# A different order at the begin of local attention: scores ahead of the last tile's copy and sums, the GLU weight split later, the first group's lag and state products ahead of the first pair's transposes

### Which function is being tuned?

```python
h = _rms(x, norm1_w) * (1 + sc1) + sh1
proj = h @ w_in
u, q, k, v = split(proj)                     # 512 | 512 (8 heads) | 128 (2 heads) | 128
# S5: y = C s + D u with the scan s[t] = A s[t-1] + B u[t]
z = gelu(y)
y_ssm = z * sigmoid(z @ w_glu + b_glu)
q, k = _rms(q, q_norm_w), _rms(k, k_norm_w)  # per head
logits = q @ k_band.T * HEAD_DIM ** -0.5 + bias   # blocks of 128 queries, bands of 256 keys
m = max(max(logits), sink); p = exp(logits - m)
y_attn = (p / (sum(p) + exp(sink - m))) @ v_band
x = x + g1 * (concat(_rms(y_ssm), _rms(y_attn)) @ w_out)
# then a gated feed-forward with a convolution of width 3
```

### What does the change do?

Scores of pairs 0 and 1 are issued before the sums of the last two tiles; pair 0 no longer waits until banks 0 and 1 are free, as its scores go to banks 4 and 5. Tile 7 is copied out by ACT and not by DVE, and ACT takes the logarithm and exponential of its sums after pair 0's exponentials. DVE does the rest of the GLU weights after pair 2's work and not ahead of the first head scaling. The lag and state products of group 0 stand ahead of pair 0's transposes; those of groups 1, 2, 3 move to pairs 2, 5, 8 (lags) and 3, 6, 10 (states), and the outputs to pairs 0, 4, 7, 11.

```diff
@@ -2043,7 +2043,7 @@
         wide_bank = (k.bank[2],) + 4 * (k.bank[3],)
         HEADS2 = (8, 4, 5, 6, 7)
         PAIRS = 16
-        LAGS_AT, STATES_AT, OUTPUT_AT = (2, 5, 8, 11), (3, 6, 9, 12), (4, 7, 10, 13)
+        LAGS_AT, STATES_AT, OUTPUT_AT = (2, 5, 8), (3, 6, 10), (0, 4, 7, 11)
         SPIN_AT = (1, 3, 5, 7, 9)
         g_heads2 = pr("g_heads2")
 
@@ -2210,16 +2210,19 @@
             first_tile(IN2 + 4, 6, k.bank[0])
             act.wait_ge(evac2a, 5)
             square(3)
-            act.wait_ge(evac2v, 5)
+            act.wait_ge(k.w_used, IN2 + 5)
+            act.activation(proj2[:, 7, :], k.bank[1][:, :], ACT.Copy).then_inc(evac2a, 1)
+            act.wait_ge(evac2a, 6)
             square(4)
-            act.wait_ge(h2_sum, 5)
-            act.activation(root_b[0:64, :], k.bank[7][0:64, :], ACT.Ln, bias=eps_col[0:64, 0:1],
-                           scale=1.0 / HD).then_inc(h2_root, 1)
-            act.wait_ge(h2_root, 2)
-            act.activation(root_b[0:64, :], root_b[0:64, :], ACT.Exp, scale=-0.5).then_inc(h2_inv, 1)
             for p in range(PAIRS + 1):
                 if p < PAIRS:
                     exps(p)
+                if p == 0:
+                    act.wait_ge(h2_sum, 5)
+                    act.activation(root_b[0:64, :], k.bank[7][0:64, :], ACT.Ln, bias=eps_col[0:64, 0:1],
+                                   scale=1.0 / HD).then_inc(h2_root, 1)
+                    act.wait_ge(h2_root, 2)
+                    act.activation(root_b[0:64, :], root_b[0:64, :], ACT.Exp, scale=-0.5).then_inc(h2_inv, 1)
                 if p == PAIRS - 1:
                     act.preload_act_table_set("gelu_apprx_tanh_and_others")
                 if p >= 1:
@@ -2358,7 +2361,6 @@
                 spin_back(0, part)
             for part in range(3):
                 spin_back(1, part)
-            next_rest(GLU)
             scale_head2(0)
             dve.wait_ge(h2_scaled, 1)
             dve.wait_ge(rel_out, 16)
@@ -2367,9 +2369,7 @@
             scale_head2(1)
             dve.wait_ge(rel_in, 16)
             chain.link(dve.tensor_copy(bias2[:, :, 256], pr("sinks")))
-            second_tile(IN2 + 4, 7)
-            dve.wait_ge(evac2a, 5)
-            dve.wait_ge(evac2v, 5)
+            dve.wait_ge(evac2a, 6)
             for b in (0, 1):
                 dve.memset(k.bank[b][:, 256:257], 0.0).then_inc(l_zero, 1)
             bias(0)
@@ -2383,6 +2383,8 @@
                     e = 3 + SPIN_AT.index(p)
                     for part in range(3 * (e % 2), 3 * (e % 2) + 3):
                         spin_back(e // 2, part)
+                if p == 2:
+                    next_rest(GLU)
                 if p == 8:
                     next_rest(OUT2)
                 if p in OUTPUT_AT:
@@ -2534,14 +2536,17 @@
             wide2(0)
             wide2(1)
             features(IN2 + 4, 1, range(6, KT)).then_inc(k.w_used, 1)
+            pe.wait_ge(h2_done, 2)
+            pe.wait_ge(h2_scaled, 2)
+            pe.wait_ge(l_zero, 2)
+            scores(0)
+            pe.wait_ge(l_zero, 4)
+            scores(1)
             pe.wait_ge(h2_root, 1)
             for m in range(3, 5):
                 sums2(m, 2)
-            pe.wait_ge(h2_done, 2)
-            pe.wait_ge(h2_scaled, 2)
-            pe.wait_ge(l_zero, 4)
-            scores(0)
-            scores(1)
+            lags(0)
+            from_states(0)
             for p in range(PAIRS):
                 if p == 2:
                     pe.wait_ge(h2_scaled, 3)
@@ -2556,9 +2561,9 @@
                 if p and p % NT == 0:
                     values(p // NT - 1)
                 if p in LAGS_AT:
-                    lags(LAGS_AT.index(p))
+                    lags(1 + LAGS_AT.index(p))
                 if p in STATES_AT:
-                    from_states(STATES_AT.index(p))
+                    from_states(1 + STATES_AT.index(p))
                 if p == 1:
                     pe.wait_ge(h2_root, 2)
                 turn(p)
```

### What did one profiled run look like?

How to read it: one execution, slowest core, us unless ns; L and a number is a source line. 1 busy time by engine, 2 the same in 40 slices (tenths; PEclk the granted TensorE clock), 3 DMA queues, 4 the chain that set the end, 5 groups by cost and what they waited for, 6 DMA issues and landing times. The chain is left out here.

```text
span 1257.3 us, 14738 instructions
## 1 busy us (share of the span) xinstructions
PE 1210.5 (96%) x5909; PEld 943.5 (75%) x5909; DVE 776.1 (62%) x1275; ACT 483.8 (38%) x739; POOL 62.2 (5%) x76
## 2 busy tenths in 40 slices
PE   7999998899999999999998998789899999999998
PEld 6786666478778788878886875468688888888887
DVE  6536675756777776866866586656655543455542
ACT  6244545734322211222365324573444422333320
POOL 0000000013000000000021000024000000000000
PEclk9999999999999999999999997889899999999999
DMA  9311111223466577262235610002022223222222
GB/s 357 128 59 67 35 68 34 101 104 106 146 223 221 170 261 248 79 203 89 81 123 137 240 53 26 34 34 101 34 101 101 80 93 113 101 101 101 69 92 90
DMA packets 31884, 144.67 MB, mean 115 GB/s; under 512 B 3303, under 2 KB 9672, under 8 KB 22600
## 3 DMA queue, kind: packets, MB, share of 16 engines
q1 hardware_dynamic: 31816, 143.73, 33.3%
HBM read 136.90 MB, written 6.82 MB: 114 GB/s over the span
## 5 line engine op out<-in xcount | busy, mean ns | idle before, releaser
L133 PE MATMUL bank<-xhi_ffn,w_hi_part 128*128 128x512 f32 x704 | 278.5, 396 | 4.4 <-DVE xlo_ffn L233 4.4
L134 PE MATMUL bank<-xlo_ffn,w_hi_part 128*128 128x512 f32 x704 | 276.1, 392 | 0.0
L121 ACT ACTIVATE w_hi_part<-w_raw 128x2048 fp32r<-128x2048 f32 (+1 forms) x95 | 164.0, 1727 | 289.7 <-PE bank L135 287.9
L135 PE MATMUL bank<-xhi_ffn,w_lo_part 128*128 128x512 f32 x704 | 275.1, 391 | 0.0
L127 DVE TENSOR_TENSOR w_lo_part<-w_raw,w_hi_part 128x2048 fp32r<-128x2048 f32 (+1 forms) x95 | 195.4, 2057 | 94.9 <-ACT w_hi_part L121 91.7
L133 PEld LDWEIGHTS bank<-xhi_ffn,w_hi_part 128*128 128x128 f32 x704 | 132.8, 189 | 35.2 <-issue 6.6
L135 PEld LDWEIGHTS bank<-xhi_ffn,w_lo_part 128*128 128x128 f32 x704 | 132.8, 189 | 30.6
L134 PEld LDWEIGHTS bank<-xlo_ffn,w_hi_part 128*128 128x128 f32 x704 | 132.5, 188 | 28.4 <-issue 0.2
L361 DVE SCALAR_TENSOR_TENSOR squares<-bank,param,squares 128x511 f32<-128x511 f32 x88 | 63.9, 747 | 85.4 <-ACT squares L344 83.8
L133 PE MATMUL bank<-hhi,w_hi_part 128*128 128x512 f32 x240 | 94.5, 394 | 0.7 <-DVE w_lo_part L127 0.7
L133 PE MATMUL bank<-hhi_half,w_hi_part 128*128 128x512 f32 x240 | 94.1, 392 | 0.0
(11 more groups left out here) (357 smaller groups left out, 1803.9 us busy)
## 6 DMA issues: line engine op xcount, KB each, us to landing
mod_w<-in_w_mod SPq DMA_DIRECT2D x32, 768.0 KB, 4.3
w_raw<-in_w_gu SPq DMA_DIRECT2D x22, 1024.0 KB, 6.4
w_raw<-in_w_down SPq DMA_DIRECT2D x32, 704.0 KB, 4.1
w_raw<-in_w_up SPq DMA_DIRECT2D x22, 1024.0 KB, 4.8
w_raw<-in_w_in_f SPq DMA_DIRECT2D x8, 1024.0 KB, 5.2
w_raw<-in_w_out SPq DMA_DIRECT2D x8, 1024.0 KB, 4.9
w_raw<-in_w_in SPq DMA_DIRECT2D x5, 1024.0 KB, 5.1
x<-in_x SPq DMA_DIRECT2D x8, 256.0 KB, 5.7
```

Source lines behind the costliest of these rows:

```text
L121: act.activation(k.whi[:, slot, 0:width], k.raw[:, slot, 0:width], ACT.Copy).then_inc(k.w_hi, 1)
L133: pe.matmul(out, whi, xhi, start=first, stop=False)
L134: pe.matmul(out, whi, xlo, start=False, stop=False)
L135: return pe.matmul(out, wlo, xhi, start=False, stop=last)
```

### How long did it take before?

| what | value |
|---|---|
| PE busy over the span | 1210.5 us (96%) |
| DVE busy | 776.1 us (62%) |
| ACT busy | 483.8 us (38%) |
| chain that ended last | PE lines 133, 134, 135: 11% each |
| 752.50 to 757.80: PE busy, DVE busy, granted clock | 2.26 us, 2.77 us, 0.84 |
| 757.80 to 777.00: PE busy, DVE busy, granted clock | 17.73 us, 12.14 us, 0.69 |
| 777.00 to 801.00: PE busy, DVE busy, granted clock | 20.06 us, 21.59 us, 0.99 |
| 801.00 to 823.00: PE busy, DVE busy, granted clock | 15.47 us, 8.32 us, 0.73 |

### What was expected?

The prediction saw the PE idle before the first scores, then VectorE and PE alternating over the 16 pairs. Its terms were put together at 5 to 7 us at best; 5.5 off 1259.7 gave 1254.2 us, range 1250.5 to 1258.5.

### What happened to the run time?

About level: a run takes 0.25% less time than it did.

The kernel after takes 1256.63 us (median of 20 runs, 1252.17 to 1260.43), the kernel before 1259.53 us over 20 runs. The ratio is 0.9975, with a 95% interval of 0.9966 to 0.9985: about 3 us are gained where 5.5 us were forecast, and the time lies inside the forecast range.

What follows compares the result with a forecast made beforehand.

Steps and rivals of the forecast that it cites:

- the scores start about 5 us earlier: Begin of local attention, second block: first scores no longer wait for copy, square, sums or the 2.28 us split; about 5 us earlier.
- the first transpose comes at nearly the same time: First pair's softmax wait: filled with first lag and state products (about 2.4 and 1.9 us), first transpose moves within 1 or 2 us.
- the rival path: Attention stage: PE clock falls, early lag products take 4.6 us, split delays pair 3; about 1261 us, slower by over 0.3% with 0.06.
- the output's combination: Pair 1: combining the first output there now delays that pair by about 1 us.
- the split fits in the hole: VectorE's 5.18 us wait for the PE: takes in the 2.28 us GLU split, using up most of the clock saving there.
- the gain credited to the groups that move up: Last pairs: last lag (3.54 us) and state products (1.94 us) leave them, counted as 3 to 4 us of these 5.5.
- the clock at pair 2: Lag products behind pair 2: with a short early PE wait the clock stays up, so they cost some 2.2 us less.
- last pairs' 3 to 4 us: Last pairs, where VectorE stood behind the last lag and state products: 3 to 4 us gained as these move up.
- the clock's 2.2 us: Lag products behind pair 2: some 2.2 us saved by the clock staying up.
- The most likely case by the forecast: Whole kernel: faster by over 0.3%, with a chance of 0.68.

### Why was the prediction right on the time and only partly on the reasons?

**What set the outcome.** Moving the GLU weight split (VectorE's subtraction that makes the low part of the GLU weights) alone accounts for the measured gain. DVE works through its program in order, and the 2.28 us of the split stood ahead of the head scaling that the first scores wait for, though its result is needed only by the GLU product. With nothing but the split moved behind pair 2 the kernel took 1256.53 us, a ratio of 0.9974 (0.9963 to 0.9986); the whole change gave 0.9975 (0.9966 to 0.9985). With the whole change made and the split alone put back it took 1260.0 us, a ratio of 1.0 (0.9985 to 1.0014). The stage, from the spread matmuls that end the projection to the first GLU matmul, shows it too: in the four kernels that have the split ahead of the head scaling it took 72.4 to 73.8 us, whatever else was changed, and in four profiles with the split behind pair 2 it took 67.1 to 69.1 us. The Trainium skill's page "PSUM — Partial Sum Buffer", in "Engine vs sequencer instructions", calls VectorE's queue strict first in, first out; the trace agrees, since the head scaling began only at 752.07 us, behind the split that ran from 749.86 for 2.28 us, though the spread matmuls that it reads had ended by 750.42 us (749.29 + 1.13):

```profile
752.07 0.74 DVE L2307 SCALAR_TENSOR_TENSOR proj<-bank,param,proj 128x512 f32<-128x512 f32 x1
```

**Right: the scores start about 5 us earlier.** They moved from 757.80 to 753.32 us, 4.5 us. By itself this bought little. With only the scores and ScalarE's copy changed the kernel took 1258.0 us, a ratio of 0.9992 (0.998 to 1.0004). On top of the moved split they changed nothing that can be measured: 0.9968 (0.9953 to 0.9982) with both, 0.9974 (0.9963 to 0.9986) with the split alone. Between these two kernels the early scores bring the first transposes 1.9 us sooner, and by pair 3's transposes 0.1 us of that is left.

**Right: the first transpose comes at nearly the same time.** 761.06 against 761.10 us. The lag and state products of the first group took 2.42 and 1.94 us ahead of it, as forecast, so the rival path, in which they run at the low clock and take 4.6 us, did not come; the output's combination delayed the second transpose by 1 us (764.62 against 763.64).

**Right: the split fits in the hole.** DVE's wait of 5.18 us became 0.68 us with the split ahead of it.

**Wrong: the gain credited to the groups that move up.** This is the step that failed. The prediction paid for the first group's products ahead of the first transpose with the lead of the scores, and took 3 to 4 us from the last pairs as the larger part of the gain. The last pairs did give it: from pair 10's transposes to the first GLU matmul took 23.15 us before and 17.35 and 17.21 us in two profiles of the kernel after, and the stretch from pair 3 to pair 10 was 1.4 and 1.3 us longer, which leaves 4.4 and 4.6 us. But the first pairs pay for it. With the whole change made and the group order alone put back, the stretch from the spread matmuls to pair 3's transposes took 21.46 us, and with the new order 25.04 and 26.66 us. Measured to the end nothing is left: with the group order changed alone the kernel took 1259.27 us (ratio 0.9994, 0.998 to 1.0008), and with it alone put back in the kernel after 1256.15 us (ratio 0.9968, 0.9953 to 0.9982). It is a trade. Alone, it delayed the first transpose by 4.3 us (16.1 us after the spread matmuls instead of 11.8), and the stage as a whole was still 0.8 us shorter (72.97 us against 73.76), so about 5 us came back later. The prediction saw that the first transpose would stand still and that the last pairs would gain, but did not ask what the early scores and the later split would give without the new order: 7.2 us to the first transpose instead of 11.5, and by the medians the same end.

**Wrong in size: the clock at pair 2.** The prediction took 2.2 us off the lag products ahead of pair 2's transposes, from 4.63 to 2.42 us. In two profiles of the kernel after they took 3.81 and 4.64 us. The clock did stay at its upper level (granted 1.00, 2.4 GHz) through the first scores and the first group's products, where the wait ahead of them is 0.98 us; with the split put back that wait was 2.59 us, and the first group's lag products took 3.36 us. It fell to the lower level (1.2 GHz) behind the wait of 2.5 us for pair 1's probabilities: the granted clock was 1.00 up to the end of that wait, then 0.87 and 0.80 up to the lag products and 0.61 and 0.50 over them, in the first and second profile. So this term gave 0.8 us or nothing.

**The sum.** The forecast's own terms do not reach what it took. The last pairs' 3 to 4 us and the clock's 2.2 us, less 1 us for the output's combination, make 4.2 to 5.2 us, and the split was said to use up most of the 2.2 us besides; the 5 to 7 us stated, and the 5.5 us taken, need a lead of the first transpose on top, and that was 0.04 us.

**Why the medians show 2.9 us and the profiled spans 7.2.** The first profile of the kernel after came from one of the two runs out of 20 with a mean granted clock of 0.990 (spans of 1250.0 and 1250.1 us); the others had 0.982 to 0.986 and spans of 1252.6 to 1258.3 us. The span goes with that clock in the kernel before too: of 35 runs of it the eight at 0.982 had a mean span of 1258.6 us and the eight at 0.985 one of 1256.3 us. At 0.985 the four runs of the kernel after had a mean of 1253.9 us, so at the same mean clock 2.4 us remain. In a second profile of it the attention stage was 1.4 us longer than in the first and what follows also 1.4 us longer; which pieces run slow in a median run was not seen. The Trainium skill, in "TensorE: Matmul & The Clock Gate", Part 1, says that the window over which the clock gate watches the engine runs freely, so that the moment of the change varies between runs of one kernel. The two profiles of the kernel after agree with that: the same lag products, behind the same work and the same wait, took 3.81 us in one and 4.64 us in the other.

**Right by luck.** 1254.2 us was forecast and 1256.63 measured, inside 1250.5 to 1258.5. The forecast gain of 5.5 us was nearly twice the measured 2.9, and the range was wide enough to hold both. The most likely case by the forecast, faster by over 0.3% (0.68), did not come: 0.9975 is 0.25% faster, within 0.3%, which had 0.26, and the interval of the ratio (0.9966 to 0.9985) reaches to both sides of that border. What earned the gain was the split's 2.28 us leaving the path of the scores. The prediction named it as one part of the scores' lead and looked for the larger part of the gain in the group order.

### What carries over to other kernels?

Look first at which work on an in-order engine stands ahead of a critical wait and is not needed there: one line moved, from the path into an idle stretch of 5.18 us, gave all that a change of the order on three engines gave. Filling a wait with work pays only if something else does not then wait for that work; measured to the end of the stage, here it took from the first pairs what it gave to the last. Judge a gain of a few us by medians of many runs, and test each part alone and left out, since here one pair of profiles showed more than twice the gain of the medians.

### What did the runs show of the hardware that was not expected?

- 2.28 us taken from DVE's path shortened the stage by 4.6 us between two profiles (73.76 to 69.13 us, with the split alone moved). The first transpose came 2.7 us sooner (9.1 us after the spread matmuls instead of 11.8); by pair 2's transposes the lead was 5.0 us (17.5 us after them instead of 22.5), most of the increase from the stretch between the first transposes and the first lag products, which had a granted clock of 0.65 before and now 1.00 and took 4.42 us instead of 6.29. Part of it was lost again at the last group's lag products, which took 4.38 us and not 3.54.
- TensorE's granted clock fell from 1.00 to 0.50 in the kernel after although the longest wait of the PE in the 15 us before was 2.5 us; the lag products that followed took 4.64 us in one profile and 3.81 in the other.
- In the five sets of runs in which ScalarE copies the last tile and takes its logarithm later, the device time exceeds the span by a median of about 2.15 us, and in the sets of the three kernels without (the kernel before among them) by about 1.88 us. These 0.3 us lie outside of the span, and no run tells their cause.
